# Products without a reader ahead of TensorE's waits, and scores that share the state banks

## The edit

TensorE gets a product of two 128x128 constants ahead of each "turn", "st" and "o" step but the first "turn": 36 + 32 + 36 - 1 = 103 of them. They go to a bank of their own (idle_b), which nothing reads, and they stand in TensorE's order in front of the waits of the step. The bank is the one that held the scores. The scores move into a free part of the two state banks, in turns. Since TensorE then writes to banks that VectorE reads, two waits are added: a state product waits until all scores made so far are masked, and a score product until all states summed so far are read.

```diff
-        zb, at_b = s.ps("zb"), s.ps("at_b")
+        zb, idle_b = s.ps("zb"), s.ps("idle_b")
+        at_b = [s_b[:, n, GV:GV + P] for n in range(2)]
...
+        def passed(step, kinds):
+
+            return [other for other in STEPS[:STEPS.index(step)] if other[0] in kinds]
+
+        def states_passed(step):
+
+            return sum(2 if kind == "st" else 1 for kind, _, _ in passed(step, ("st", "ss")))
...
-                        dve.tensor_tensor(at[0:rows, n % 2, 0:rows], at_b[0:rows, 0:rows], allowed[:, :],
+                        dve.tensor_tensor(at[0:rows, n % 2, 0:rows], at_b[n % 2][0:rows, 0:rows], allowed[:, :],
...
                     if n >= 2:
                         pe.wait_ge(S_ready, n - 1)
+                    pe.wait_ge(at_ready, len(passed(step, ("turn",))))
                     pe.matmul(s_b[:, n % 2, 0:GV], lhsT, rhs, start=True, stop=True).then_inc(s_summed, 1)
+
+                def keep_busy():
+
+                    pe.matmul(idle_b[:, 0:P], ident[:, :], mask[:, :], start=True, stop=True)
 
                 for step in STEPS:
                     kind, h, x = step
+                    if kind in ("turn", "st", "o") and step != ("turn", 0, 0):
+                        keep_busy()
...
                         if n:
                             pe.wait_ge(at_ready, n)
-                        pe.matmul(at_b[0:rows, 0:rows], ke[h % 2][:, c0:c0 + rows], qe[h % 2][:, c0:c0 + rows],
+                        if states_passed(step):
+                            pe.wait_ge(S_ready, states_passed(step))
+                        pe.matmul(at_b[n % 2][0:rows, 0:rows], ke[h % 2][:, c0:c0 + rows], qe[h % 2][:, c0:c0 + rows],
                                   start=True, stop=True).then_inc(at_summed, 1)
```

## The program it belongs to

```
def step(S, inp):                      # one chunk of one head
    qi, ki, vi, li = inp
    b = cumsum(li); bl = b[last]
    qe = qi * exp(b)
    A = where(mask, qe @ (ki * exp(-b)).T, 0)        # masked scores
    o = qe @ S + A @ vi
    S = exp(bl)[:, None] * S + (ki * exp(bl - b)).T @ vi
    return S, o
```

## The kernel as it stood

| | before |
|---|---|
| time, median of 3 runs | 5190.88 us (5187.36 to 5191.03) |
| profiled execution, its own time | 5190.69 us |
| its span in the trace | 5188.9 us |
| TensorE's matmuls (PE), busy in the span | 4418.0 us (85%) |
| VectorE (DVE) | 3384.1 us (65%) |
| GpSimd (POOL) | 1676.8 us (32%) |
| ScalarE (ACT) | 1073.8 us (21%) |
| GLA's work on TensorE | from about 952 to 1188 us |

### One profiled run, no edit

One profiled execution on the slowest core, in us unless ns is written; L12 is line 12 of the kernel. 1 busy time (PEld: TensorE's weight loads), 2 busy tenths in 40 slices (PEclk: granted clock), 3 DMA queues, 4 the chain that ended last, 5 costly groups with the idle time before them and its releaser, 6 DMA issues. The chain is left out here.

```text
span 5188.9 us, 80815 instructions
## 1 busy us (share of the span) xinstructions
PE 4418.0 (85%) x30956; PEld 2983.2 (57%) x30956; DVE 3384.1 (65%) x6715; ACT 1073.8 (21%) x2102; POOL 1676.8 (32%) x1412
## 2 busy tenths in 40 slices
PE   8899999785888887997977739999999899989970
PEld 2899999563777775653877734443434343434430
DVE  0432232345767772112877837999999999999998
ACT  2100000333444442125233320101110110011001
POOL 0000000000222220000133345566666566656666
PEclk9899999666999998998989869999999999999995
DMA  6222222222101103214022059999999999999987
GB/s 230 80 90 98 91 90 90 95 93 73 30 25 42 30 21 119 110 53 162 28 81 83 17 147 354 376 377 367 363 377 387 344 379 356 400 335 387 370 340 300
DMA packets 356821, 1010.87 MB, mean 195 GB/s; under 512 B 39518, under 2 KB 123422, under 8 KB 352514
## 3 DMA queue, kind: packets, MB, share of 16 engines
q0 software_dynamic: 156672, 570.49, 28.1%
q1 hardware_dynamic: 199820, 435.98, 23.6%
HBM read 902.35 MB, written 103.99 MB: 194 GB/s over the span
## 5 line engine op out<-in xcount | busy, mean ns | idle before, releaser
L2667 PE MATMUL peer_v_b<-peer_vt,peer_mix 128*128 128x512 f32 x2048 | 942.6, 615 | 128.3 <-DVE peer_mix L2504 78.1
L2655 PE MATMUL peer_s_b<-dense_hT_d,peer_ut 128*128 128x512 f32 x2048 | 900.6, 593 | 51.8 <-DMA peer_G2s<-mod 51.8
L2440 POOL DMA_INDIRECT peer_ring<-in_peer_v,peer_idx x544 | 708.8, 1303 | 290.0 <-issue 161.3
L2667 PEld LDWEIGHTS peer_v_b<-peer_vt,peer_mix 128*128 128x128 f32 x2048 | 401.7, 198 | 653.4 <-issue 503.9
L2434 POOL DMA_INDIRECT peer_ring<-in_peer_u,peer_idx x544 | 596.2, 1096 | 497.7 <-DVE peer_acc L2556 238.0
L2655 PEld LDWEIGHTS peer_s_b<-dense_hT_d,peer_ut 128*128 128x128 f32 x2048 | 389.6, 190 | 542.1 <-issue 490.2
L1423 POOL TENSOR_TENSOR rw_An<-rw_abT,rw_join 128x256 f32<-128x256 f32 x160 | 145.7, 917 | 1718.9 <-DVE rw_abT L1333 1335.3
L2556 DVE SCALAR_TENSOR_TENSOR peer_acc<-peer_ring,peer_coef,peer_acc 128x1024 f32<-128x1024 f32 x534 | 653.7, 1279 | 0.0
L2593 DVE CUSTOM_DVE_ANT_0 peer_ring<-peer_ring,peer_h 128x1024 f32<-128x1024 f32 x544 | 637.8, 1219 | 2.0 <-DVE peer_h L2570 1.0
L56 PE MATMUL proj_acc<-proj_hT_high,proj_w_low 128*128 128x352 f32 x1584 | 512.6, 324 | 26.4 <-DVEq L363 26.4
L57 PE MATMUL proj_acc<-proj_hT_low,proj_w_high 128*128 128x352 f32 x1584 | 509.1, 321 | 0.0
(11 more groups left out here) (418 smaller groups left out, 6584.3 us busy)
## 6 DMA issues: line engine op xcount, KB each, us to landing
peer_ut<-in_peer_ut SPq DMA_DIRECT2D x128, 512.0 KB
peer_vt<-in_peer_v SPq DMA_DIRECT2D x128, 512.0 KB
pT<-proj_o SPq DMA_DIRECT2D x66, 528.0 KB, 3.0
proj_w<-in_w_in SPq DMA_DIRECT2D x66, 512.0 KB
G<-route_G SPq DMA_DIRECT2D x16, 2048.0 KB
peer_gt<-G SPq DMA_DIRECT2D x128, 256.0 KB
mod_w<-in_w_ada SPq DMA_DIRECT2D x12, 2048.0 KB, 8.1
peer_ring<-in_peer_u,peer_idx POOLq DMA_INDIRECT x544
```

The lines of the kernel that those rows point to most:

```text
L2440: pool.indirect_dma_start(out=ring[:, k, :], out_offset=None, in_=t["peer_v"], in_offset=bass.IndirectOffsetOnAxis(ap=idx[U % 2][:, k:k + ...
L2655: last = pe.matmul(s_b[:, n % 3, :], ut[:, n % UT, k, :], hT_d[:, k, :], start=(k == 0), stop=(k == KD - 1))
L2667: last = pe.matmul(v_b[:, m % 4, :], mix[:, part % 2, e, tokens], vt[:, part % 2, e, cols], start=(e == 0), stop=(e == PART - 1))
```

## Measured

New time over old: 1.0057, so slower.

| | before | after |
|---|---|---|
| time, median of 4 runs each | 5190.95 us (5187.36 to 5195.94) | 5221.58 us (5209.51 to 5225.30) |
| ratio | | 1.0057, 95% interval 1.0040 to 1.0074 |
| profiled execution, its own time | 5190.69 us | 5209.51 us |
| its span in the trace | 5188.9 us | 5207.7 us |

The kernel before has one run more here than in the table ahead of the forecast. The kernel became 31 us slower; the forecast was 13 us faster. The profiled execution of the changed kernel is the fastest of its four, so the trace shows 19 us of the 31.

What follows compares the result with a forecast made beforehand. The prediction took TensorE as nearly the only limit in the GLA part, at a mean granted clock of 0.67. A 45 us clock gain against 24 us for products and 8 us for waits made about -13 us: 5178 us, between 5160 and 5222.

Steps and rivals of the forecast that it cites:

- a gain of 45 us from the clock: GLA part on TensorE: added products hold the high clock level over 100 us of low time, giving 45 us back.
- 24 us for the products: TensorE in the GLA part: 97 counted two-pass products at about 0.25 us each at the high level cost 24 us.
- 8 us for the new waits: TensorE in the GLA part: new waits for the masking (0.289 us each) and for state reads cost an estimated 8 us.
- The fear that the clock keeps its pattern: GLA part: added products fill few gaps; 97 at a mix of 0.39 us plus waits give 5235 us; slower: chance 0.30.
- 100 us of low time: GLA part: what remains of 156 us at 1.2 GHz after load waits, work only shortening them, and four-column sample products.
- 97 products: Those of the 103 that count; the last ones of two heads lie before load waits and cost nothing.
- such work, which only shortens a wait for a load: TensorE in the GLA part: 16 us of low-level work taken off the 156 us that could gain from the clock.

## Afterwards

### Why the prediction was wrong

**The main cause.** The two waits that the shared bank needs made the kernel slower, and the added products gave back only a part. With both waits put on the kernel before, the scores in their own bank and no products, it took 5244.19 us against 5186.17 (58 us more, ratio 1.0113). With the bank move and no products it took 5238.18 us against 5189.92 (48 us). With the products and no bank move it took 5195.79 us (6 us more). The whole change, waits and products, cost 31 us (5221.58 against 5190.95).

**The steps that failed: the waits first.** The forecast added up a gain of 45 us from the clock, 24 us for the products and 8 us for the new waits. Two of these terms failed, the waits and the gain. For the waits it took the length of one masking (0.289 us) and some state reads. On the kernel before, each wait alone cost about four times the whole allowance: 31 us for the state products behind the masking, 33 us for the score products behind the state reads. On top of the products the two cost 26 us (5221.58 against 5195.79). The allowance was off in three ways.
- A wait costs the whole way to VectorE and back. In the 20 places where a state product follows the scores at once, it started 0.24 to 0.57 us after the scores' start and, with both waits, 0.68 to 1.24 us after it: 19.3 us together in place of 7.8.
- A wait for VectorE is a wait for what stands ahead in VectorE's order. With the second wait alone, one score product stood idle for 1.80 us, because the state sums stood behind 3.7 us of the next head's preparation. From the last transposes to the scores, the 36 "turn" steps together took 22.1 us with both waits in place of 12.7.
- The waits lowered TensorE's clock. With both on the kernel before, the mean granted clock of the GLA part went from 0.67 to 0.62, and its length from 236 to 274 us in the traced execution. Length times clock is the part's time as if all of it ran at 2.4 GHz: 0.67 x 236 = 158 us before and 0.62 x 274 = 170 us with the waits. At the old clock these 12 us more would be 170 / 0.67 = 254 us, 18 us longer; by this estimate the other 20 of the 38 us are the lower clock. The low time grew from 156 to 2 x 0.38 x 274 = 208 us. On top of the products the clock hardly fell: the part ran at 0.78 for 242 us with the products alone and at 0.77 for 260 us in the changed kernel.

The clock gate is told of in the Trainium skill, TensorE: Matmul & The Clock Gate, section "Part 1: The HAM clock gate (the "warmup" mystery)": the slow state is the default, and activity releases it. The traces agree in direction, 0.67 to 0.78 with the products alone and 0.67 to 0.62 with the waits alone. A busy record is no measure of the clock in these traces: with products of 4 columns in place of 128 the records filled 278.60 of 311 us at a clock of 0.57, with the full products 220.78 of 260 us at 0.77.

**What was right: the clock rises.** The forecast said that the products would raise the granted clock and that this would give more time back than they cost. The first half holds: 0.67 to 0.77 in the changed kernel and 0.78 with the products alone, and cutting the products to 4 columns took it down to 0.57 and cost 43 us. The fear that the clock keeps its pattern, which made the forecast's slower case of 5235 us, did not come true. The time lies near that case, but for another reason. It also lies inside the stated range of 5160 to 5222 us, by less than half a microsecond; that is luck, since the sum had two terms wrong.

**What was mis-sized: how much it gives back.** The forecast wanted 100 us of low time turned into high time, a gain of 45 us, against 24 us for 97 products. With the products alone the low time fell by 50 us, from 156 to 2 x 0.22 x 242 = 106 us. Length times clock rose from 158 to 0.78 x 242 = 189 us, 31 us for 103 products, 0.30 us each at the high level where the forecast had 0.25. The 50 us of low time gave some 25 us back where the forecast had 45: half of the gain and somewhat more of the cost came, and the products alone ended at a loss of 6 us in place of a gain of 21. A part went into the waits for two loads, which grew from 20.4 to 26.5 us in these traces. The forecast had set aside such work, which only shortens a wait for a load, with 16 us; why the rest of the low time stayed low, no run shows. Of the 44 us between forecast and result, some 27 are thus the products (6 us lost in place of 21 won) and some 18 the waits (26 us on top of the products in place of 8). The first made a gain into about nothing, the second made the kernel slower.

**How the two parts play together.** On the kernel before, the products lose 6 us; on the kernel with the bank move, they win 17 us (5221.58 against 5238.18). In the second the clock was at 0.61 without them and there was more to win back, and they stand in gaps that the waits opened: the seen idle time before state products for the masking went from 8.0 to 3.5 us. With products of 4 columns in place of 128 the kernel with the bank move took 5264.50 us, 26 us more than with none; so the 17 us came with the clock of the full products, 0.77 beside 0.57. The products thus mend a third of what the bank move broke, and the waits cost less with them (26 us) than without (48 us).

**Why the bank move needs waits at all.** The Trainium skill, PSUM — Partial Sum Buffer, section "PSUM bank collisions raise a hardware error", has it that two engines may not access the same PSUM bank at once within the same 32 partitions, at different columns either. No run here shows a collision. What the runs show is the price of the order that keeps TensorE's writes and VectorE's reads of a shared bank apart.

**What stays open.** The split of the waits' cost between delay and clock is an estimate from one traced execution of each kernel, and the traced one with both waits (5226.31 us) is 18 us faster than its median. The places counted above add up to some 21 us of delay (19.3 - 7.8 and 22.1 - 12.7), near the estimate's 18, but they hold some of the lower clock too. No run holds the clock fixed. The products alone were tried behind the waits for their banks, not ahead of all waits as in the change; what that shift is worth was not measured.

### What to carry to other kernels

Before a result moves into a bank that another engine reads, list the waits that this brings, and read in the timeline what stands ahead of the awaited instruction in the other engine's order: here two waits that the profile shows as 8 and 10 us of idle time cost 33 and 31 us. Filler products can raise TensorE's clock and still earn nothing; weigh their full step, start to start, against the low time that a run really loses. When a change has two parts, run each alone: here the part that looked like housekeeping set the outcome.

### What the runs showed of the hardware

The seen idle time of a wait on TensorE was a poor measure of its price in this part: with state products waiting for the masking, 10.0 us of gaps stood beside 31 us of lost time, with the mean granted clock at 0.62 in place of 0.67. And filler products with as many records and nearly the same busy time, 49.5 against 55.6 us, left the GLA part at a clock of 0.57 with 4 columns and at 0.77 with 128, 43 us apart.
